# Moving the causal mask of the mLSTM decay matrix from VectorE into TensorE's accumulation

## What was changed

VectorE's four additions of `neg` are taken out. TensorE makes the masked decay itself: it leaves the spread row's accumulation open, adds identity times `neg` into columns 0 to 127, spreads the row's second half once more into columns 256 to 383, and adds identity times `neg` there. ScalarE waits for TensorE's last matmul of the head instead of VectorE's addition. Fillers, other waits and PSUM banks stay as they are.

```diff
@@ -302,8 +302,7 @@
     ("rg.var", 1), ("rg.out", 1), ("ml.conv", 1), ("ml.rows", 1), ("ml.qk", 1),
-    ("ml.dec_rows", 1), ("ml.gcol", 1), ("ml.masked0", 1), ("ml.masked1", 1),
-    ("ml.masked2", 1), ("ml.masked3", 1), ("mg.up", 32), ("ml.sd", 4), ("ml.kw", 4),
+    ("ml.dec_rows", 1), ("ml.gcol", 1), ("mg.up", 32), ("ml.sd", 4), ("ml.kw", 4),
@@ -1045,7 +1044,7 @@
                     fill(f"ml.logd{h}")
-                    act.wait_ge(*dve_of.at(f"ml.masked{h}", l))
+                    act.wait_ge(*pe_of.at("ml.logd", l, h))
                     if h >= 2:
@@ -1725,17 +1724,7 @@
-                def mask_decay(h):
-
-                    dve.wait_ge(*pe_of.at("ml.logd", l, h))
-                    bank = mW[:, h % 2, :].rearrange("p (a b) -> p a b", a=2)
-                    v.tensor_tensor(bank[:, :, 0:P], mW[:, h % 2, 0:256].rearrange("p (a b) -> p a b", a=2),
-                                    mid(C("neg"), 2), ADD).then_inc(*dve_of.step(f"ml.masked{h}"))
-
                 for h in range(4):
-                    if h % 2 == 0:
-                        mask_decay(h)
-                        mask_decay(h + 1)
                     fill(f"ml.qk{h}")
@@ -2470,7 +2459,10 @@
                         one = con[0:4, CC["ident"] + h:CC["ident"] + h + 1].broadcast_to([4, P])
-                        mm(mW[:, b, 0:256], one, MR[0:4, 3 * T:3 * T + TP]).then_inc(*pe_of.step("ml.logd", h))
+                        mm(mW[:, b, 0:256], one, MR[0:4, 3 * T:3 * T + TP], True, False)
+                        mm(mW[:, b, 0:128], C("ident"), C("neg"), False, True)
+                        mm(mW[:, b, 256:384], one, MR[0:4, 3 * T + P:3 * T + TP], True, False)
+                        mm(mW[:, b, 256:384], C("ident"), C("neg"), False, True).then_inc(*pe_of.step("ml.logd", h))
```

## The program it belongs to

```python
def step(carry, inp):
    C, n, m = carry
    qc, kc, vc, ic, fc = inp
    b = jnp.cumsum(fc, axis=-1)
    log_d = jnp.where(mask, b[..., :, None] - b[..., None, :] + ic[..., None, :], -jnp.inf)
    log_inter = b + m[..., None]
    m_t = jnp.maximum(log_inter, log_d.max(-1))
    dmat = jnp.exp(log_d - m_t[..., None])
    inter = jnp.exp(log_inter - m_t)
    s = jnp.einsum('bhtd,bhsd->bhts', qc, kc) * dmat
    num = (jnp.einsum('bhts,bhsv->bhtv', s, vc)
           + inter[..., None] * jnp.einsum('bhvk,bhtk->bhtv', C, qc))
```

## Baseline

| | before |
|---|---|
| median of 3 runs | 1745.43 us (1745.07 to 1746.31) |
| profiled execution | 1746.31 us, span 1744.4 us |
| mean granted TensorE clock | 0.988 |
| TensorE matmul, busy | 1682.9 us, 96% |
| VectorE, busy | 1372.4 us, 79% |
| ScalarE, busy | 936.8 us, 54% |
| chain that ended last | TensorE 85%, VectorE 11%, ScalarE 2% |

### Its profile

The page is one execution under the profiler, slowest core; times in us unless marked ns, Lnnn a source line. Parts: engine busy times, 40 slices in busy tenths (PEclk is TensorE's granted clock), DMA queues, the critical chain, the costliest instruction groups (busy, mean ns, idle before and its releaser), DMA issues.

```text
span 1744.4 us, 27603 instructions
## 1 busy us (share of the span) xinstructions
PE 1682.9 (96%) x10705; PEld 1428.6 (82%) x10705; DVE 1372.4 (79%) x1709; ACT 936.8 (54%) x984; POOL 15.2 (1%) x32
## 2 busy tenths in 40 slices
PE   7988999999999999899989999999999999999997
PEld 6977888899998987687868788787877878787886
DVE  4877875575564887766578989898998989899896
ACT  4634423244333552442436677766777767776774
POOL 1000000000001000000000000000000000000000
PEclk9999999999999999999999999999999999999999
DMA  7533323355552443232728989898998989899880
GB/s 266 204 100 120 101 100 124 147 192 180 183 194 88 168 161 119 92 122 75 278 97 309 342 338 358 325 340 327 359 340 332 355 326 352 326 360 341 342 329 25
DMA packets 59600, 402.77 MB, mean 231 GB/s; under 512 B 8704, under 2 KB 9376, under 8 KB 11600
## 3 DMA queue, kind: packets, MB, share of 16 engines
q1 hardware_dynamic: 54432, 393.60, 60.9%
q0 software_dynamic: 1600, 3.97, 0.7%
q10 hardware_dynamic: 3440, 3.41, 0.6%
HBM read 396.47 MB, written 4.49 MB: 230 GB/s over the span
## 4 chain that ended last, share of the span: by engine, by line
PE 85%; DVE 11%; ACT 2%; issue 1%; DMA 1%; POOL 0%; DVEq 0%; ACTq 0%; SPq 0%; POOLq 0%
PE mA L2253 56%; PE mW L2253 26%; DVE slots_rounded L1585 1%; PE mA L2163 1%; DVE SCR L1426 1%; PE mW L2256 1%; DMA slots<-in_w_in_dram 0%; DVE V L2019 0%; PE mW L2140 0%; DVE SCR L1750 0%; DVE BIG L1819 0%; DVE SQ L1998 0%; DVE SQ L2001 0%; DVE SCR L1428 0%; DMA small<-in_m_dram 0%
## 5 line engine op out<-in xcount | busy, mean ns | idle before, releaser
L1196 DVE TENSOR_TENSOR ring_low<-ring,WH 128x2048 fp32r<-128x2048 f32 x216 | 490.5, 2286 | 38.3 <-ACT WH L800 37.3
L800 ACT ACTIVATE WH<-ring 128x2048 fp32r<-128x2048 f32 x212 | 405.6, 1919 | 124.2 <-PE mA L2253 77.2
L2253 PE MATMUL mA<-XH,slots_rounded 128*128 128x264 f32 x1696 | 362.9, 290 | 3.5 <-DVE SCR L1501 2.8
L2253 PEld LDWEIGHTS mA<-XH,slots_rounded 128*128 128x128 f32 x1696 | 278.5, 189 | 11.6 <-issue 5.4
L2253 PE MATMUL mA<-WH,XEH 128*128 128x512 f32 x704 | 281.5, 400 | 2.6 <-issue 2.6
L2253 PE MATMUL mA<-WH,XEL 128*128 128x512 f32 x704 | 276.1, 392 | 0.0
L2253 PE MATMUL mA<-ring_low,XEH 128*128 128x512 f32 x584 | 230.2, 394 | 0.0
L2253 PE MATMUL mA<-XL,slots_rounded 128*128 128x264 f32 x672 | 192.9, 287 | 0.0
L2253 PEld LDWEIGHTS mA<-WH,XEH 128*128 128x128 f32 x704 | 132.5, 188 | 35.2 <-issue 5.0
L2253 PEld LDWEIGHTS mA<-WH,XEL 128*128 128x128 f32 x704 | 133.0, 189 | 32.1
L1196 DVE TENSOR_TENSOR more_low<-more_ring,WH 128x2048 fp32r<-128x2048 f32 x48 | 109.8, 2288 | 30.1 <-ACT WH L800 29.9
(11 more groups left out here) (464 smaller groups left out, 2925.7 us busy)
## 6 DMA issues: line engine op xcount, KB each, us to landing
ring<-in_moe_dram SPq DMA_DIRECT2D x216, 1024.0 KB, 4.8
slots<-in_w_in_dram SPq DMA_DIRECT2D x58, 1024.0 KB, 4.9
more_ring<-in_moe_dram SPq DMA_DIRECT2D x48, 1024.0 KB, 4.9
slots<-in_ffn_up_dram SPq DMA_DIRECT2D x22, 1024.0 KB, 4.9
slots<-in_ffn_down_dram SPq DMA_DIRECT2D x12, 1024.0 KB, 4.8
slots<-in_w_branch_dram SPq DMA_DIRECT2D x8, 1024.0 KB, 4.9
slots<-in_w_out_dram SPq DMA_DIRECT2D x8, 1024.0 KB, 5.3
con<-in_const_dram SPq DMA_DIRECT2D x1, 1314.5 KB, 14.1
```

Source lines behind the costliest of these rows:

```text
L800: nact.activation(WH[:, HI_SLOT[j % PAIR], :], expert_slot(j), ACT.Copy).then_inc(weights_hi, 1)
L1196: v.tensor_tensor(expert_low(j), expert_slot(j), WH[:, HI_SLOT[j % PAIR], :].bitcast(F32), ALU.subtract)\
L2253: return nc.tensor.matmul(out, w, x, start=start, stop=stop, skip_group_check=True)
```

## Expected

VectorE was taken to set the pace where the change acts, with TensorE waiting. Gains of 3.6 us (first layer) and 2.9 us (second) made 6.5, about 5 kept: 1740.2 us, range 1737.5 to 1744.8 us.

## On the chip

The edit cost 0.57% of the run time.

| | before | after |
|---|---|---|
| median of 4 executions | 1745.25 us (1744.89 to 1746.31) | 1758.32 us (1754.52 to 1759.92) |
| median of all 18 executions of after on record | | 1755.03 us (1748.62 to 1760.33) |
| ratio to before | | 1.0057, 95% interval 1.0034 to 1.0081 |
| profiled execution, its span | 1746.31 us, 1744.4 us | 1754.92 us, 1753.1 us |
| TensorE matmul, busy | 1682.9 us | 1694.1 us |

The change makes the kernel slower, by about 10 us: the ratio goes with the median of the 18 executions (1755.03 / 1745.25 = 1.0056), while three of the four in the first row lie above it. Both traces can be laid side by side by the start of the same instructions. The next table counts from the first decay matmul of each layer's mLSTM stage; "filler on VectorE" is the addition that follows the numerators, the point where both orders have settled.

A forecast was written before the change was run, and what follows sets the result against it.

The forecast's parts named there:

- The price of an added matmul: Three more 128-column TensorE matmuls per head in each layer: an estimated 0.7 us per head, 1.4 us per pair.
- VectorE's part: Masks removed, 1.6 us per layer: head 0 product at about 104.9 instead of 105.40 us, second query-key pair 0.5 us earlier.
- The clock: Second query-key pair onward: TensorE stays busy, clock at 1.0; pair 0.9 instead of 1.65 us, filler 1.6 instead of 3.32.
- the forecast gain of 5 us: Both layers' stages together 6.5 us faster, some lost in waits placed for the old order, about 5 us kept.
- The slower case: Clock falls anyway, there or later, and 5.6 us of added matmuls are paid on TensorE, 96% busy: 1749 us; chance 0.08.

## Review

### Why the prediction was wrong

The prediction said 1740.2 us, faster; the kernel took 1758.3 us against 1745.3, and 1755.0 us over all 18 executions on record (ratio 1.0057, 1.0034 to 1.0081).

**The main cause.** The change puts matmuls of 4 contraction rows and of 128 rows in turn, seven changes of rows in each pair of heads, and each change costs TensorE time. Between matmuls of the same number of rows, where nothing had to be waited for, the next weight load began together with the last record of the matmul before. Behind a change of rows it began only 0.20 us after the start of that record, which itself is 0.27 us long (0.30 us behind one of 256 columns, 0.37 us long), and the first record behind it was followed 0.1 us later than otherwise. With the same matmuls grouped, the four of 4 rows and then the four of 128, the kernel took 1744.5 us, 0.9998 of the time before (0.9986 to 1.0010). The pair of heads took 2.59 us grouped and 3.75 us in the change's order, both at full clock: 1.16 us for six changes of rows, 0.19 us each. It isn't that a mask matmul waits for the columns to which it adds: the spread behind it, which writes columns anew, came as late (0.20 us). The trace before shows the same in other branches: at full clock, behind a record of 128 columns, the next one began 0.20 us later where the rows went from 64 to 128 (16 times) or from 128 to 8 (8 times), and 0.11 us later (median of 262) between two of 128 rows. The Trainium skill says in TensorEngine Tiling (Array Packing), Key Properties, that "Changing tiling mode (not just tile) drains the TensorE". If a matmul of 4 rows counts as another tiling mode than one of 128, which no run here tests, the traces agree with it, and 0.19 us is what it costs here.

**The price of an added matmul was the step that failed.** It was taken by width, from records of 256 columns that followed one another with the same 4 rows: 0.23 us for 128 columns, 5.6 us for all 24. (The sum has a slip: six records at half of 0.28 us are 0.84 us per head and not 0.7, 6.7 us for all 24; that is not what made the forecast wrong.) In the trace after, a 128-column matmul took 0.42 us at full clock and 0.72 us at half clock. In the first layer six of the twelve ran at each, so 6 x 0.42 + 6 x 0.72 = 6.8 us for that layer alone, 2.4 times the estimate; in the second three ran at full clock and nine at half, 7.8 us. Grouped, the eight matmuls of a pair took 2.59 us, and the before kernel's two spreads 1.05 us, so the six added ones cost 1.54 us, 0.26 each: the estimate was nearly right for an order that the change doesn't have. The diff showed the other order, and the trace before had the price of a change of rows in it, on the weight load of the query-key matmuls (64 rows) that followed the decays (4 rows):

```profile
103.09 0.73 PEld L2253 LDWEIGHTS mW<-SCR 64*128 64x128 f32 x8 [0.33 <-issue]
```

A weight load that is idle 0.33 us with nothing to wait for, while the loads within the two spreads and the filler ahead of it ran ahead, was the sign that went unread.

**VectorE's part held only where TensorE got nothing to do for it.** The prediction took VectorE's additions out of the way and had VectorE's product of head 0 (query-key product times decay) and the second query-key pair come 0.5 us earlier, TensorE's added work included. Without VectorE's four additions a layer, and with nothing given to TensorE, the kernel took 1742.2 us, 0.9983 of before (0.9974 to 0.9993), and that product came 2.0 us behind the first decay instead of 3.4. In the change VectorE's filler (work of other streams) did start right behind its copies, but VectorE then waited 3.18 us for TensorE ahead of the product of head 0: it came at 106.0 us, 5.0 us behind the first decay, where 2.9 us were forecast (104.9 us). In the grouped order it came 3.5 us behind it, and the second query-key pair 6.2 us instead of 6.0, so the 0.5 us did not come there either.

**The clock was the second step that failed in the change.** The prediction said that added work would fill TensorE's idle 2.64 us and so keep the clock at 1.0. The idle time was filled, with TensorE shown busy without a gap, and the granted clock fell to 0.50 all the same, at 105.3 us, for 10.2 us; before, it fell at 107.6 us, during the idle time, for 6.8 us. In the second layer it was 0.50 for 13.7 us; before, for 10.2 us in two stretches, the first of them mostly ahead of the first decay. The matmuls in that time took longer: the second pair of the first layer took 6.63 us from its first decay to its query-key matmuls, against 2.77 us in the grouped order. 1.16 us of these 3.86 us are the changes of rows at full clock; the other 2.7 us came with the low clock. In the grouped order's profiled execution the clock stayed at 1.0 through the stage of both layers and that execution took 1739.5 us, as the prediction describes. But it was the fastest of twelve, which ran up to 1753.3 us, and their median is the time before: with the matmuls in the better order the forecast gain of 5 us did not come either.

**How much is order, how much is clock.** With TensorE's matmuls in the change's order and VectorE's additions kept, the second layer's decays ran at full clock, and its second query-key pair came 8.7 us behind the first decay (0.3 us of it a wait for VectorE). In the grouped order, at full clock too, it was 6.2 us; in the change 11.5 and 12.9 us. So the order by itself cost some 2.3 us per layer (twelve changes of rows at 0.19 us), and the low clock 2.8 and 4.2 us more, in one execution of each. Whole executions with the same mean granted clock give the order more: the change took 1748.6 and 1748.7 us at 0.991 and 0.992 and 1754.5 to 1755.0 us at 0.987, the grouped order 1740.5, 1739.5 and 1747.4 us. That is 7 to 9 us of the 10.6 us between the medians of 1755.0 and 1744.5 us, with few executions, timed on different occasions. The change loses without a lower clock.

**What isn't settled.** Whether the changes of rows caused the clock to fall earlier, or only coincided with it. Moving the filler between the pairs didn't hold the clock and gave 1758.2 us; a kernel with no added work had it fall during an idle time of 1.64 us.

**The slower case was named but under-priced.** It said 1749 us, by the 5.6 us. The added matmuls took 14.6 us in the two layers; 5.3 us of that filled the two idle times of 2.64 us, and the 9.3 us left are close to the 9.7 us by which the stages grew. That they are so close is partly luck: spreads and query-key matmuls at the low clock cost more as well, and the first layer's filler and numerators less.

### What to carry to other kernels

Price a matmul that is added between others by its neighbours: if the number of contraction rows changes in front of it and behind it, add the two changes, some 0.2 us each at full clock here, and each of them is about as much as the 0.22 us of a matmul of 128 columns in fp32. Order the matmuls of one step by their row count before judging an idea by its time; here that order alone was worth about 0.6%. And a TensorE that the profile shows as busy isn't by that a TensorE that keeps its clock: read the granted clock over the stretch.

### What the runs showed of the hardware

- At full clock the four spreads of two heads in fp32 (4 rows, 768 columns in all), one behind the other, took 1.50 us; four matmuls of 128 rows and 128 columns took 1.09 us with a change of rows behind them. In turn, one of 128 columns took 0.42 us, at either row count.
- At half clock a one-record fp32r matmul of 128 rows and 128 columns between two of 4 rows took 0.40 us, against 0.72 us for fp32 with two records: one record less saved 0.32 us.
- The granted clock fell to 0.50 while no slice showed TensorE idle, at 105.3 us in the kernel after. With the clock at 0.50 the eight records of the query-key pair took 1.65 us, at 1.00 0.92 us.
